# The last two q units computed inside the attention slots, with reordered slots and gates

## What was changed

Units 11 and 12 of the input projection (q chunks 4 to 7) leave the groups ahead of attention and are cut into 16 pieces of 256 or 320 rows, one in each of slots 0 to 15. These slots take heads of chunks 0 to 3 first, for query blocks 0 to 3, then those of chunks 4 to 7 for the same blocks; slots 16 to 31 go on as before. HT is still read in slots 0 to 15, so these slots have buffers of their own in other places (S2E, PbE, PTsE, OfE, st4E). The gates lie closer (GSTEP), the ring's buffers are given out by last use, the gain row gGr is loaded ahead of the bias copies, V is transposed in another bank, and the sample values are multiplied for both kv heads in one matmul of 64 columns, in two banks, with the halves that belong together read out.

```diff
+    S2E = [sb("S2E%d" % i, o, [4, 256]) for i, o in enumerate((37448, 49360))]
+    PbE = [sb("PbE%d" % i, o, [1024], BF16) for i, o in enumerate((26832, 38984, 39496))]
+    PTsE = [sb("PTsE%d" % i, 36424 + 512 * i, [1024], BF16) for i in range(2)]
+    OfE = [sb("OfE%d" % i, 22736 + 1024 * i, [1024]) for i in range(4)]
+    st4E = [sb("st4E%d" % i, 22192 + 16 * i, [16]) for i in range(4)]
...
-    ADA_AFTER = {w_: 13 + w_ for w_ in range(6, 13)}
+    ADA_AFTER = {6: 19, 7: 20}
+    ADA_STEP = {7: 21, 11: 22, 13: 23, 16: 24, 19: 25}
+    ADA_SLOT = {2 + 5 * i_ // 3: 26 + i_ for i_ in range(12)}
+    ADA_SLOT.update({23: 38, 27: 39})
+    T_WO = 22
     RINGU = [("a", n_) for n_ in range(16)]
     RINGU += [("h", 0), ("a", 16), ("h", 1), ("a", 17), ("h", 2), ("a", 18)]
-    for w_ in range(6, 13):
-        RINGU += [("i", w_), ("a", ADA_AFTER[w_])]
-    RINGU += [("a", n_) for n_ in range(26, 38)] + [("o", 0), ("a", 38), ("o", 1), ("o", 2), ("a", 39)] + [("o", u_) for u_ in range(3, 8)]
-
-    HOME = [p_ % 4 if p_ < 16 else (p_ - 16) % 5 for p_ in range(len(RINGU))]
+    RINGU += [("i", 6), ("a", 19), ("i", 7), ("a", 20), ("i", 8), ("a", 21), ("i", 9), ("a", 22), ("a", 23), ("i", 10), ("a", 24), ("a", 25)]
+    RINGU += [("i", 11)] + [("a", n_) for n_ in range(26, 30)] + [("i", 12)] + [("a", n_) for n_ in range(30, 38)]
+    RINGU += [("o", 0), ("a", 38), ("o", 1), ("o", 2), ("a", 39)] + [("o", u_) for u_ in range(3, 8)]
...
+    HOME = [p_ % 4 if p_ < 16 else p_ - 16 for p_ in range(21)]
+    for p_ in range(21, len(RINGU)):
+        HOME.append(min(range(5), key=lambda h_: max(last_use(q_) for q_ in range(p_) if HOME[q_] == h_)))
...
-    FM = [("k", 0), ("v", 0)] + [("q", c) for c in range(8)]
+    FM = [("k", 0), ("v", 0)] + [("q", c) for c in range(4)]
...
+    QP = [(11 + i_ // 8, i_ % 2, ((0, 256), (256, 256), (512, 256), (768, 320))[i_ % 8 // 2]) for i_ in range(16)]
...
+    GSTEP = [1, 4, 5, 8, 9, 11, 12, 14, 15]
+
+    def qp_bank(i):
+        return ps[6 if i % 2 == 1 and i >= 3 else 3]
+
+    SLOTS = [("p", i_ // 2, i_ % 2) for i_ in range(8)] + [("p", i_ % 4, 2 + i_ // 4) for i_ in range(8)]
+    SLOTS += [("p", qb_, m_) for qb_ in range(4, 8) for m_ in range(4)] + [("s", i_, 0) for i_ in range(4)]
...
+    def S2_of(t):
+        return S2E[t % 2] if t < 16 else S2[t % 2]
...
+    def sample_half(part, kvh):
+
+        rows = slice(64 * kvh, 64 * kvh + 64)
+        return rows, ps[SPB[part]][rows].rearrange("p (b k c t) -> p k c b t", b=8, k=2, c=8)[:, kvh]
...
+        e.dma_start(out=gGr, in_=gGr_d.partition_broadcast(128)).then_inc(ld_row, 16)
...
-        e.wait_ge(ld_bS, 64)
-        e.dma_start(out=gGr, in_=gGr_d.partition_broadcast(128)).then_inc(ld_row, 16)
+        e.wait_ge(ld_row, 16)
         e.dma_start(out=gAr, in_=gAr_d.partition_broadcast(128)).then_inc(ld_row, 16)
...
-        e.wait_ge(ld_row, 32)
+        e.wait_ge(ld_row, 16)
         for s_ in range(1, 9):
+            if s_ == 3:
+                ada_evict(21, 7)
             gate_norm(s_ - 1)
-            if s_ % 2 == 1:
-                ada_evict(21 + s_ // 2, 7)
             gate(s_)
-        e.wait_ge(in_ev, NIN - N_V)
+            if s_ == 3:
+                e.wait_ge(v_tr, 1)
+                e.tensor_copy(V[:, 0:8, :, 0:64], ps[7].bitcast(BF16).rearrange("p (t k d) -> p t k d", t=8, k=2)).then_inc(v_cp, 1)
+            if s_ == 4:
+                e.wait_ge(v_tr, 2)
+                e.tensor_copy(V[0:64, 8, :, 0:64], ps[7].bitcast(BF16)[0:64, 0:128].rearrange("p (k d) -> p k d", k=2)).then_inc(v_cp, 1)
+                e.tensor_copy(V[:, 9, :, 0:64], ps[7].bitcast(BF16)[:, 128:256].rearrange("p (k d) -> p k d", k=2)).then_inc(v_cp, 1)
+                e.wait_ge(v_cp, 4)
+                e.tensor_copy(KTz, KT).then_inc(kz_v, 1)
+                e.wait_ge(kz_v, 1)
+                for part in (KTz[:, 0:TP].rearrange("p (a b) -> p a b", b=128)[:, :, 0:1], KTz[:, TM:TM + 1].unsqueeze(2)):
+                    i = e.memset(part, 0.0)
+                i.then_inc(kz_v, 1)
+            if s_ == 5:
+                ada_evict(22, 7)
+            if s_ == 6:
+                ada_evict(23, 7)
+        ada_evict(24, 7)
...
+        def q_evict(i):
+
+            w_, j, (o, n) = QP[i]
+            idx, bank = 2 * (w_ - 9) + j, qp_bank(i)
+            e.wait_ge(in_mm, G_FM + NFM + i + 1)
+            x = e.activation(MTA[:, o // 128:o // 128 + 2, idx, :], bank[:, 0:256].rearrange("p (t c) -> p t c", t=2), AF.Identity, scale=-0.125)
+            if n == 320:
+                x = e.activation(MTA[:, 8, idx, 0:TS], bank[:, 256:320], AF.Identity, scale=-0.125)
+            x.then_inc(in_ev, 1)
 
...
+            if 1 <= t <= 16:
+                q_evict(t - 1)
...
+            if i in ADA_STEP:
+                if i == 11:
+                    e.wait_ge(v_cp, 4)
+                ada_unit(ADA_STEP[i], 7)
+
+        def q_piece(i):
+
+            w_, j, (o, n) = QP[i]
+            w = unit(pos_in(w_)).rearrange("p (k j c) -> p k j c", k=16, j=2)
+            if i == 3:
+                e.wait_ge(gm_cp, 9)
+            elif i >= 1:
+                e.wait_ge(in_ev, G_FM + NFM - N_V + (i if i < 3 else i - 1))
+            for kc in range(16):
+                x = e.matmul(qp_bank(i)[:, 0:n], w[:, kc, j, :], HT[:, kc, o:o + n], start=kc == 0, stop=kc == 15)
+            x.then_inc(in_mm, 1)
...
+            if m >= 2:
+                e.wait_ge(in_ev, G_FM + NFM - N_V + 8 * (m - 2) + 2 * (qb // 2) + 2)
...
-                    for j in range(4):
-                        b_, kvh = 2 * (2 * qb + i) + j // 2, j % 2
-                        hp = slice(kvh * 64, kvh * 64 + 64)
-                        out = ps[5][hp, b_ * 32:(b_ + 1) * 32]
-                        e.matmul(out, Vc[:, b_, hp], PTs[t % 2][:, i * 128 + 32 * j:i * 128 + 32 * j + 32], start=True, stop=False)
-                        x = e.matmul(out, Vn[0:4, b_, kvh, 0:64], PTs[t % 2][0:4, 256 + i * 128 + 32 * j:256 + i * 128 + 32 * j + 32],
-                                     start=False, stop=True)
+                    for j in range(2):
+                        b_ = 2 * (2 * qb + i) + j
+                        out = ps[SPB[qb // 2]][:, (b_ % 8) * 64:(b_ % 8 + 1) * 64]
+                        e.matmul(out, Vc[:, b_, :], PTs_of(t)[:, i * 128 + 64 * j:i * 128 + 64 * j + 64], start=True, stop=False)
+                        x = e.matmul(out, Vn[0:4, b_, :, :].rearrange("p k d -> p (k d)"),
+                                     PTs_of(t)[0:4, 256 + i * 128 + 64 * j:256 + i * 128 + 64 * j + 64], start=False, stop=True)
...
+            if t < len(QP):
+                q_piece(t)
```

More of the change, by code:

```diff
@@ L125, in build_program @@
     V = sb("V", 34704, [10, 2, 66], BF16)
-    Vn = sb("Vn", 35368, [16, 2, 66], BF16)
+    Vn = sb("Vn", 35368, [16, 2, 64], BF16)
     GO = [sb("GO%d" % i, 36424 + 1024 * i, [1024]) for i in range(2)]
@@ L140, in build_program @@
     S1n = sb("S1n", 51168, [2, 4])
-    biasS1 = sb("biasS1", 51176, [2, 132])
+    biasS1 = sb("biasS1", 44240, [2, 132])
     biasS = sb("biasS", 22544, [132])
@@ L191, in build_program, with last_use @@
     x1L = sb("x1L", 40144, [16, 256])
-    sqf = [sb("sqf%d" % i, 3600 + 256 * i, [512], BF16) for i in range(3)]
-    RB4 = sb("RB4", 4368, [TM])
     ps = [nc.alloc_psum_tensor("ps%d" % i, [128, 512], F32).ap() for i in range(8)]
     ada_order = [u for i in range(8) for u in (i, 8 + i)] + list(range(16, 48))
-    ADA_AFTER = {w_: 13 + w_ for w_ in range(6, 13)}
+    ADA_AFTER = {6: 19, 7: 20}
[3 more added lines that the diff above has]
+    T_WO = 22
     RINGU = [("a", n_) for n_ in range(16)]
     RINGU += [("h", 0), ("a", 16), ("h", 1), ("a", 17), ("h", 2), ("a", 18)]
-    for w_ in range(6, 13):
-        RINGU += [("i", w_), ("a", ADA_AFTER[w_])]
-    RINGU += [("a", n_) for n_ in range(26, 38)] + [("o", 0), ("a", 38), ("o", 1), ("o", 2), ("a", 39)] + [("o", u_) for u_ in range(3, 8)]
-    HOME = [p_ % 4 if p_ < 16 else (p_ - 16) % 5 for p_ in range(len(RINGU))]
+    RINGU += [("i", 6), ("a", 19), ("i", 7), ("a", 20), ("i", 8), ("a", 21), ("i", 9), ("a", 22), ("a", 23), ("i", 10), ("a", 24), ("a", 25)]
+    RINGU += [("i", 11)] + [("a", n_) for n_ in range(26, 30)] + [("i", 12)] + [("a", n_) for n_ in range(30, 38)]
+    RINGU += [("o", 0), ("a", 38), ("o", 1), ("o", 2), ("a", 39)] + [("o", u_) for u_ in range(3, 8)]
+    def last_use(pos):
+        kind, u = RINGU[pos]
+        if kind == "o":
+            return T_WO + 2 * u + 1 if u < 3 else 100
+        if kind == "i" and u > 8:
+            return {9: -7, 10: -1, 11: 7, 12: 15}[u]
+        if kind == "a" and u > 21:
+            return [s_ - 20 for s_, n_ in ADA_STEP.items() if n_ == u][0] + 0.5 if u < 26 else [t_ for t_, n_ in ADA_SLOT.items() if n_ == u][0] + 0.5
+        return pos - 200
+    HOME = [p_ % 4 if p_ < 16 else p_ - 16 for p_ in range(21)]
+    for p_ in range(21, len(RINGU)):
+        HOME.append(min(range(5), key=lambda h_: max(last_use(q_) for q_ in range(p_) if HOME[q_] == h_)))
```

(135 more changed lines are left out.)

9 lines of the change are left out of this document (3 added, 6 removed).

## The program it belongs to

```
mod = silu(c) @ w_ada + b_ada                  # adaLN, six vectors per row
h = rmsnorm(x, g_pre_mix) * (1 + sc_m) + sh_m
q, k, v, gu, gv = split(h @ w_in)              # q 1024, k 128, v 128, gu 1024, gv 1024
attn = sink_attend(q, k, v, bias, window 128)  # 16 heads of 64, 2 kv heads, blocks of 128
gmlp = gelu(gu) * (tril(w_s) @ rmsnorm(gelu(gv)) + b_s)   # chunks of 128, 8 heads
x = x + gt_m * rmsnorm(concat(rmsnorm(attn), rmsnorm(gmlp)) @ w_out, g_post_mix)
h = rmsnorm(x, g_pre_ff) * (1 + sc_f) + sh_f
x = x + gt_f * rmsnorm(square(relu(h @ w_ff1)) @ w_ff2, g_post_ff)
```

## Where the time went without the edit

| what | value |
|---|---|
| median of 3 runs | 1584.15 us (1582.74 to 1584.65) |
| profiled execution | 1583.91 us, span of its slowest core 1581.8 us |
| TensorE busy, of that span | 1445.3 us (91%) |
| VectorE, ScalarE busy | 616.1 us (39%), 460.5 us (29%) |
| slots 0 to 21 (first scores to first output group) | 359.2 to 434.75 us |
| 320 to 340 us (q groups and gates) | TensorE busy 20.00 of 20, granted clock 1.00 |
| 450 to 460 us (slots with an output group) | TensorE busy 9.75 of 10, VectorE 5.64, granted clock 1.00 |

### Its profile

How to read it: one execution, slowest core, us unless ns; L and a number is a source line. 1 busy time by engine, 2 the same in 40 slices (tenths; PEclk the granted TensorE clock), 3 DMA queues, 4 the chain that set the end, 5 groups by cost and what they waited for, 6 DMA issues and landing times.

```text
span 1581.8 us, 32272 instructions; the slowest of 8 cores (1572.5 to 1581.8 us)
## 1 busy us (share of the span) xinstructions
PE 1445.3 (91%) x12020; PEld 857.3 (54%) x12020; DVE 616.1 (39%) x1522; ACT 460.5 (29%) x1001; POOL 153.5 (10%) x188
## 2 busy tenths in 40 slices
PE   1349799898799999999999999999999999999995
PEld 0138687456655785744444444544444444544584
DVE  0032375447964557320023323323323323323467
ACT  1354434346664577413310010010010010010044
POOL 1001033101100000100000000000000000000033
PEclk9999899996799999999999999999999999999998
DMA  9999999969994749994444444444444444446159
GB/s 197 242 165 161 157 172 153 168 121 145 165 165 84 181 85 235 229 162 78 81 83 77 81 83 78 79 84 79 79 84 79 77 85 79 78 85 133 28 68 160
DMA packets 107174, 190.78 MB, mean 121 GB/s; under 512 B 10336, under 2 KB 27600, under 8 KB 107024
## 3 DMA queue, kind: packets, MB, share of 16 engines
q0 software_dynamic: 79408, 151.53, 59.8%
q1 hardware_dynamic: 27616, 37.20, 8.5%
HBM read 315.02 MB, written 18.31 MB: 211 GB/s over the span
## 4 chain that ended last, share of the span: by engine, by line
PE 80%; DVE 6%; DMA 5%; ACT 3%; issue 3%; SPq 2%; another core or an unknown queue 0%; DVEq 0%; ACTq 0%; POOLq 0%
PE ps L1611 30%; PE ps L1623 30%; PE ps L1517 7%; PE ps L1310 5%; PE ps L1388 3%; DMA XT<-xT 3%; SPq L393 2%; DMA ring<-win_u 1%; DMA gAr<-gAr 1%; PE ps L1278 1%; DVE GV L659 1%; DVE S L761 1%; DVE tmpa L603 1%; PE ps L1452 1%; PE ps L1499 1%
## 5 line engine op out<-in xcount | busy, mean ns | idle before, releaser
L1623 PE MATMUL ps<-HID,fring 128*128 128x512 bf16 (+3 forms) x3200 | 480.7, 311 | 0.0
L1623 PEld LDWEIGHTS ps<-HID,fring 128*128 128x128 bf16 x3200 | 251.6, 98 | 220.8
L1212 ACT ACTIVATE rl<-ps 128x512 f32<-128x512 f32 (+2 forms) x200 | 85.8, 459 | 659.6 <-PE ps L1611 659.1
L1611 PE MATMUL ps<-MTA,fring 128*128 128x512 bf16 (+2 forms) x1600 | 268.9, 311 | 1.7 <-ACT GU L1154 1.7
L1611 PE MATMUL ps<-GU,fring 128*128 128x512 bf16 (+2 forms) x1600 | 268.8, 311 | 0.0
L919 DVE TENSOR_TENSOR ACC<-ps,ACC 128x512 f32<-128x512 f32 (+2 forms) x352 | 173.3, 516 | 226.6 <-PE ps L1623 225.7
L865 DVE TENSOR_TENSOR HID<-rl 128x512 bf16<-128x512 f32 (+2 forms) x192 | 92.9, 512 | 350.0 <-ACT rl L1212 350.0
L1611 PEld LDWEIGHTS ps<-GU,fring 128*128 128x128 bf16 x1600 | 125.8, 98 | 114.7
L1611 PEld LDWEIGHTS ps<-MTA,fring 128*128 128x128 bf16 x1600 | 125.6, 98 | 115.0 <-issue 1.8
L515 POOL DMA_DIRECT2D fring<-wff_u x64 | 47.4, 741 | 740.1 <-PE ps L1623 361.9
L1310 PE MATMUL ps<-ring,HT 128*128 128x256 bf16 x720 | 86.3, 281 | 15.3 <-DMA ring<-win_u 5.8
(11 more groups left out here) (212 smaller groups left out, 1266.0 us busy)
## 6 DMA issues: line engine op xcount, KB each, us to landing
fring<-wff_u POOLq DMA_DIRECT2D x64, 1024.0 KB, 9.0
ring<-wada_u POOLq DMA_DIRECT2D x40, 1024.0 KB, 17.4
ring<-win_u POOLq DMA_DIRECT2D x12, 1024.0 KB, 23.2
ring<-wout_u POOLq DMA_DIRECT2D x10, 1024.0 KB, 15.9
XT<-xT SPq DMA_DIRECT2D x16, 608.0 KB, 37.4
fring<-wada_u POOLq DMA_DIRECT2D x8, 1024.0 KB, 8.9
xc<-xT SPq DMA_DIRECT2D x16, 256.0 KB, 3.9
xc<-xT SPq DMA_DIRECT2D x32, 128.0 KB, 7.4
```

The source lines that it names most:

```text
L1212: e.activation(rl[G % 2][:, 0:n], ps[FBANK[(1, G)]][:, 0:n], AF.Relu).then_inc(f1_a, 1)
L1611: i = e.matmul(ps[FBANK[(1, G)]][:, 0:n], w[:, kc, j % 2, :], tiles_of(MTA if kc < 8 else MTG, kc % 8, (o, n)), start=kc == 0, stop=kc == 15)
L1623: i = e.matmul(ps[FBANK[(2, G)]][:, 0:n], w[:, k8, (m % 4) * 128:(m % 4 + 1) * 128], HID[:, (g * 8 + k8) % 16, o:o + n], start=k8 == 0, st ...
```

## A guess before measuring

TensorE was taken to bound the q groups and VectorE the first attention slots. Terms of -29.5, +16.5, -8 and +4 summed to -17 us, giving 1567 us, range 1557 to 1580.

## Timing with the edit

New time over old: 0.9898, so faster.

The changed kernel took 1566.28 us (median of 4 runs, 1565.83 to 1567.86) against 1583.45 us for the kernel before (median of 4 runs): a ratio of 0.9898, interval 0.9883 to 0.9913, 17 us less.

A forecast was written before the change was run, and what follows sets the result against it.

The forecast's parts named there:

- Four q chunks taken out of the groups ahead of attention: Groups ahead of attention: four q column chunks leave, each 7.37 us at full clock, taking 29.5 us off the path.
- The added work in slots 0 to 21: Attention slots 0 to 21: 66 us for the first 16 and 26 for the rest, 92 instead of 75.5, adding 16.5.
- TensorE-bound and so at full clock: Slots 0 to 15: with the pieces, about 4.1 us a slot on average, bound by TensorE at full clock, 66 us.
- The gain row of the gates loaded earlier: Gate steps ahead of attention: asking for the row earlier returns 6 us of TensorE waiting and about 2 of clock.
- Nine gate steps put closer together, into 20 groups instead of 32: Groups ahead of attention: a VectorE and ScalarE chain of about 5.5 us a gate, as long as the spacing, costs 4 us.
- The other side, weights late in the ring and 1599 us: Slots 0 to 15: late adaLN weights keep the clock near 0.66, about 98 us instead of 66; any slower result given 0.06.

## Afterwards

### Why the prediction was right in its total, and where its terms were off

Forecast were 1567 us and -17 us; measured 1566.28 and -17. The main cause is the one named: q work was taken out of a stage in which TensorE is the bound and put into attention slots in which it had room. With the two q units put back ahead of attention and all other edits kept, the kernel lost 12 us of its 17 (0.9974 of the time before instead of 0.9898). But two terms were wrong, and one was missing. That these errors cancel, and the total agrees to 1 us, is luck.

**Four q chunks taken out of the groups ahead of attention, forecast -29.5 us: right.** The stage was 30.2 us longer with them back. The forecast took 7.37 us a chunk from the chain of waits at full clock. The Trainium skill ("TensorE: Matmul & The Clock Gate", section "Back-to-back issue gap") gives N/2.4 + 2.5 ns at full clock as the gap of a single matmul of N columns. By that, an estimate for 16 of 256 columns is 1.75 us, and this trace's 16-matmul pieces stand with 1.75 us. For a stream of weight loads and matmuls the same section puts 512 columns at about 131 ns; here 16 of them take 3.47 us, 217 ns each, and the measurement decides.

**The added work in slots 0 to 21, forecast +16.5 us: +15.3 measured, right in its sum, not in its make-up.** Slots 0 to 15 were to take 66 us and took 64.9 up to the last piece; slots 16 to 21, with four output norms in a row, were to take 26 and took 25.4. The forecast gave TensorE 1.8 us a slot besides the piece and the adaLN unit, read from a later slot. That slot also has the transposes of an output block and a sum of squares, which slots 0 to 15 do not have. The kernel before, core 5, chain of waits, start us, us:
```profile
450.42 0.45 PE ps L1490 x8
451.11 0.21 PE ps L1499
```
Without these 0.66 us, 1.1 are left, and the changed kernel has slots of 2.92 us with a piece of 1.75 in them: 1.2. The forecast also counted ten adaLN units where there are nine, and left the 1.8 us of the wider pieces out of its 66 us, which would have been 67. With 16 x 2.9, 9 x 0.8 and 1.8 us for the wider pieces, 55 us would be the floor. The other 9 or 10 us are for the most part idle time (5.8 us in core 0, of which 3.6 for two evictions) and stretches below full clock. So two errors of about 10 us cancel here. Moving those two evictions ahead shortened the slots by 0.9 us in the median core and 2.0 in the mean, as the wait for the last gate grew by 2.0.

**"TensorE-bound and so at full clock": nearly.** The granted clock was 0.96 in slots 0 to 15 and 0.73 in 16 to 21, or 0.89 in all against 0.63 before. The added work is 29.8 us at full clock (16 x 1.75 + 1.8), yet TensorE's busy time in slots 0 to 21 rose by only 19.0 (59.6 to 78.6) and its idle time fell by 3.5. By these sums 11 of the 29.8 us were paid by the old work running at the higher clock and 3.5 by filled gaps, which leaves the 15.3. Here a stretch with much idle time at a clock near its lower level had more room than its idle time says. The Trainium skill ("TensorE: Matmul & The Clock Gate", Part 1) puts it that "the default state is throttled, and activity releases the throttle"; these slots agree, 0.63 without the pieces and 0.89 with them.

**The gain row of the gates loaded earlier, forecast -8 us (6 of waiting, 2 of clock): wrong, -3.8.** This term was mis-sized. TensorE's 6.2 us wait was read on the slowest core of the kernel before, where this wait was longest; the other seven waited 1.9 to 4.0 us for that operation. With the row early alone, the stage shrank by 7.5 us on the core that was read (97.7 to 90.2), but by 3.8 in the median. The kernel's time could not follow that one core: another, held up elsewhere, was only 0.4 us faster. The row was also not the one thought of: the gates use gGr, which had landed when VectorE's wait began, and VectorE stood for a second row, gAr, that the gates do not use. The edit took that wait away too.

**Nine gate steps put closer together, into 20 groups instead of 32, forecast +4 us: +6.1.** The mechanism was right, a chain through VectorE and ScalarE that is as long as the spacing of the gates, the size too small. With the gates close and all 32 groups in place, TensorE idled for 6.6 us of the stage; with them wide and the row early, for 1.5. V's transposes and the adaLN units moved along with the gates, and what that did was not measured apart.

**Sample values for both kv heads in one matmul, forecast nothing: -3.3.** The term was missing. With the old form put back alone, the stage from slot 22 to the last sample write took 93.5 us again instead of 90.2. Half of the 64 matmuls are gone, and the rest start every 0.13 us as before.

The two terms row and gates together came out at +2.3 instead of -4, 6.3 us worse; chunks, slots, sample values and the start of the kernel together 5.6 us better.

**The other side, weights late in the ring and 1599 us: did not happen.** TensorE waited for a ring load for 0.4 us in one core at most, and the clock in slots 0 to 15 was 0.96, not 0.66.

### What to carry to other kernels

To move TensorE work from a stage that it bounds into one that another engine bounds, price the second stage at the clock that it will have once the work is there: here 30 us of work went in for 15 us of time. Take a slot's price from a slot that holds the same work. Read a wait on all cores before it becomes a term, since the slowest core may be the slowest because of it, and look which load it ends with: here it was one that the waiting step did not use. And matmuls with few columns cost by their number: look for pairs that can share one.

### What the runs showed of the hardware that was not expected

In the kernel before, a filler of 16 matmuls of 256 columns in each of attention slots 0 to 15 lengthened slots 0 to 21 by 10.6 us, and one with half the columns by 8.9 us. The smaller one left TensorE at a granted clock of 0.79 (0.90 with the larger, medians of the cores), and in core 0 the first 21 us at 0.50 to 0.62; it also came with 4.3 to 6.8 us in which TensorE stood without a reason in the profile. That the lower clock takes back most of what the smaller filler saves fits these numbers but was not tested by itself.
